# Output projection of a hybrid diffusion layer: row loads spread over the weight units, one gate row, three residual buffers

## The chip, the cores and the metric

The kernel runs on one core of one Trainium2 chip. The metric is the device time of one execution in microseconds (us), from the first to the last instruction and what lies around them; lower is better. TensorE does matrix products, VectorE and ScalarE work on rows, GpSimd helps, and SyncE (SP) issues nearly all transfers between HBM and the on-chip memory, on one queue that 16 DMA engines serve.

## The reference, cut to what matters

One layer for 128 context tokens and 1024 latent tokens of width 2048. Three mixers give `y_a`, `y_b`, `y_c`; the stage of this document is their output projection with the gate, the residual, the first LayerNorm and the modulation for the experts:

```python
sh1, sc1, gt1, sh2, sc2, gt2 = jnp.split(mod[:, None, :], 6, axis=-1)
...
o = jnp.concatenate([y_a, y_b, y_c], axis=-1).astype(x.dtype) @ w_out[l]
x = layer_norm(ALPHA * x + gt1 * o, ln1_g[l], ln1_b[l])
h = x * (1 + sc2) + sh2
m = ec_moe(h, router_w[l], w_gate[l], w_up[l], w_down[l])
```

`gt1`, `sc2` and `sh2` are one row for the context and another for the latents; `ln1_g` and `ln1_b` are one row each.

## The kernel before

The kernel is a row of stages with a barrier between them: modulation, input projection, recurrences, output projection, routing and experts, final norm. Only the output projection is touched.

**Tiles and units.** The 1152 tokens are nine tiles of 128 rows: tile 0 is the context, tiles 1 to 8 the latents. Three tiles make a group. The product runs in 96 weight units `(g, hf, k)`: group g, half hf of the 2048 output columns, slice k of the 2048 inputs, so 32 units a group. A unit loads 128 x 1024 weights (`op_wr`, five buffers) and, in the first half of a group, a slab of 128 x 384 transposed mixer outputs (`op_yr`, four buffers). ScalarE rounds both to the matmul's format (`op_wH`, `op_yH`, the function `high(n)`), VectorE forms the rest (`op_wL`, `op_yL`, `low(n)`), and TensorE multiplies high by high, low by high and high by low: 18 matmuls of 512 columns a unit, in pairs, into six banks. ScalarE and VectorE run two units ahead in the program.

**Row work.** At the end of each half group ScalarE copies the banks to `op_a`. The rows of a finished group then go through `OutputRows` in small pieces (a generator for each engine), one piece per unit of the next group: gate (`op_a` times `op_gt`), res (plus ALPHA times the residual x in `op_x`), then ScalarE's sum and square (which overwrite `op_x`), and VectorE's norm, x1, hs and h2 (again in `op_x`). A tile has six pieces, a group two more ahead; gate and res of the next tile stand in the first two pieces of the tile before. Pieces of group 0 run in units 32 to 51, those of group 1 in units 64 to 83, and those of group 2 after the last unit.

**What sets the order.** Each engine runs its own program in order and waits on semaphores. In SP's program, unit n first waits for `wL_made` n + 1, then issues the weights of unit n + 5; in a first half it then waits for `yL_made` and issues the slab of four units on; then comes its piece of the row work, with waits of its own. `first_loads` issues, behind the first five weights and four slabs, x of tiles 0 and 1, the gate rows of context and latents, the two LayerNorm rows, and the sc and sh rows of the context. In the row work SP writes x1 (to `ACC`) in piece 4 of a tile and h2 in piece 5; behind the h2 of tile 0 it loads sc and sh of the latents, and behind every h2 it waits until that write has landed and loads x of two tiles on into the same buffer.

In the profile the residual x shows as `op_x<-scratch_X`, and the h2 write as `scratch_H<-op_x`.

Of the kernel before, what the change touches and what calls it, by code (L numbers as in the profile page):

```python
# [11 lines left out]
ALU = mybir.AluOpType  # L12
ACT = mybir.ActivationFunctionType
AX = mybir.AxisListType

P = 128
D = 2048
# [3 lines left out]
NT = T // P  # L21
# [207 lines left out]
class RwkvFeatures:  # L229
# [4 lines left out]
    PER = 14  # L234
# [653 lines left out]
class Lru:  # L888
# [4 lines left out]
    PER = 23  # L893
# [1393 lines left out]
class OutputRows:  # L2287


    PRE, PER = 2, 6  # L2290

    def __init__(self, nc, d, s, a, groups):
        self.d, self.a, self.groups = d, a, groups
        self.gt = s.sb("gt", [P, 2, D])
        self.sc, self.sh, self.lg, self.lb = (s.sb(n, [P, D]) for n in ("sc", "sh", "lg", "lb"))
        self.x = s.sb("x", [P, 2, D])
        self.total, self.mean, self.square = (s.sb(n, [P, NT]) for n in ("total", "mean", "square"))
        self.rstd, self.epsc = s.sb("rstd", [P, NT]), s.sb("epsc", [P, 1])
        self.gt_in, self.ln_in, self.eps_set = s.sem("gt_in"), s.sem("ln_in"), s.sem("eps_set")
        self.row_in, self.scaled, self.ln_scaled = s.sem("row_in"), s.sem("scaled"), s.sem("ln_scaled")  # L2300
        self.x_in = [s.sem(f"x_in{i}") for i in range(2)]
        self.x1_out, self.h2_out = ([s.sem(f"{n}{t}") for t in range(NT)] for n in ("x1_out", "h2_out"))
        self.evicted = s.sem("evicted")
        self.act_s = Steps(s.sem("act_s"), "sum mean square root")
        self.dve_done = s.sem("dve_done")
        self.after, self.order = {}, {}
        for i, g in enumerate(groups):
            for j, t in enumerate(g):
                self.after[t] = 4 * g[0] + 2 * len(g) + 2 * (j + 1)
        for nxt, t, v in self.pieces():  # L2310
            names = [(("gate", "res")[v], nxt)] if nxt is not None and v < 2 else []
            if t is not None and v >= 2:
                names += [(x, t) for x in (("inv", "norm"), ("x1",), ("hs",), ("h2",))[v - 2]]
            for x in names:
                self.order[x] = len(self.order) + 1
# [8 lines left out]
                    yield nxt, t, v  # L2324

    def load_x(self, sp, t):
        sp.dma_start(self.x[:, t % 2], self.d["X0"][t * P:(t + 1) * P, :]).then_inc(self.x_in[t % 2], 16)

    def load_rows(self, sp, c):
        for dst, seg in ((self.sc, 4), (self.sh, 3)):  # L2330
            sp.dma_start(dst[:], self.d["MOD"][c, seg * D:(seg + 1) * D].partition_broadcast(P)).then_inc(self.row_in, 16)

    def first_loads(self, sp):
        for t in range(2):
            self.load_x(sp, t)
        for c in range(2):
            sp.dma_start(self.gt[:, c], self.d["MOD"][c, 2 * D:3 * D].partition_broadcast(P)).then_inc(self.gt_in, 16)
        for dst, name in ((self.lg, "ln1_g"), (self.lb, "ln1_b")):
            sp.dma_start(dst[:], self.d[name].partition_broadcast(P)).then_inc(self.ln_in, 16)
        self.load_rows(sp, 0)  # L2340

    def sync(self, sp):
        d, dve_done = self.d, self.dve_done
        for nxt, t, v in self.pieces():
            if t is not None and v == 4:
                sp.wait_ge(dve_done, self.at("x1", t))
                sp.dma_start(d["ACC"][t * P:(t + 1) * P, :], self.a[:, t % 4]).then_inc(self.x1_out[t], 16)
            if t is not None and v == 5:
                sp.wait_ge(dve_done, self.at("h2", t))
                sp.dma_start(d["H2"][t * P:(t + 1) * P, :], self.x[:, t % 2]).then_inc(self.h2_out[t], 16)  # L2350
                if t == 0:
                    self.load_rows(sp, 1)
                if t + 2 < NT:
                    sp.wait_ge(self.h2_out[t], 16)
                    self.load_x(sp, t + 2)
            yield
        for t in range(NT):
            sp.wait_ge(self.x1_out[t], 16)
            sp.wait_ge(self.h2_out[t], 16)
# [4 lines left out]
    def scalar(self, act):  # L2364
        for nxt, t, v in self.pieces():
            if t is not None and v < 2:
                at = lambda n: act.wait_ge(self.act_s.sem, self.act_s.at(n, t))
                col = lambda b: b[:, t:t + 1]
                rows = self.a[:, t % 4]
                if v == 0:  # L2370
                    act.wait_ge(self.dve_done, self.at("res", t))
                    self.act_s.done(act.activation(self.x[:, t % 2], rows, ACT.Copy, accum_out=col(self.total)), "sum")
                    at("sum")
                    self.act_s.done(act.activation(col(self.mean), col(self.total), ACT.Copy, scale=-1.0 / D), "mean")
                else:
                    at("mean")
                    self.act_s.done(act.activation(self.x[:, t % 2], rows, ACT.Square, bias=col(self.mean), accum_out=col(self.square)), "square")
                    at("square")
                    if t == 0:
                        act.wait_ge(self.eps_set, 1)  # L2380
                    self.act_s.done(act.activation(col(self.rstd), col(self.square), ACT.Sqrt, bias=self.epsc[:, 0:1], scale=1.0 / D), "root")
            yield

    def vector(self, dve):
        for nxt, t, v in self.pieces():
            at = lambda n, t: dve.wait_ge(self.dve_done, self.at(n, t))
            done = lambda ins: ins.then_inc(self.dve_done, 1)
            if nxt is not None and v < 2:
                a, x = self.a[:, nxt % 4], self.x[:, nxt % 2]
                if v == 0:  # L2390
                    dve.wait_ge(self.evicted, self.after[nxt])
                    dve.wait_ge(self.gt_in, 32)
                    done(dve.tensor_tensor(a, a, self.gt[:, min(nxt, 1)], ALU.mult))
                else:
                    dve.wait_ge(self.x_in[nxt % 2], 16 * (nxt // 2 + 1))
                    at("gate", nxt)
                    done(dve.scalar_tensor_tensor(a, x, ALPHA, a, ALU.mult, ALU.add))
            if t is not None and v >= 2:
                a, x, col = self.a[:, t % 4], self.x[:, t % 2], lambda b: b[:, t:t + 1]
                if v == 2:  # L2400
                    dve.wait_ge(self.act_s.sem, self.act_s.at("root", t))
                    done(dve.reciprocal(col(self.rstd), col(self.rstd)))
                    if t == 0:
                        dve.wait_ge(self.ln_in, 32)
                        for par in (self.lg, self.lb):
                            dve.tensor_scalar(par[:], par[:], ALPHA, None, ALU.mult).then_inc(self.ln_scaled, 1)
                        dve.wait_ge(self.ln_scaled, 2)
                    done(dve.scalar_tensor_tensor(a, a, col(self.mean), self.lg[:], ALU.add, ALU.mult))
                if v == 3:
                    at("norm", t)  # L2410
                    done(dve.scalar_tensor_tensor(a, a, col(self.rstd), self.lb[:], ALU.mult, ALU.add))
                if v == 4:
                    at("x1", t)
                    if t < 2:
                        dve.wait_ge(self.row_in, 32 * (t + 1))
                        if t:
                            at("hs", 0)
                        dve.tensor_scalar(self.sc[:], self.sc[:], 1.0, 1.0 / ALPHA, ALU.add, ALU.mult).then_inc(self.scaled, 1)
                        dve.wait_ge(self.scaled, t + 1)
                    done(dve.tensor_tensor(x, a, self.sc[:], ALU.mult))  # L2420
                if v == 5:
                    at("hs", t)
                    done(dve.tensor_tensor(x, x, self.sh[:], ALU.add))
            yield


def output_projection(nc, d):
# [5 lines left out]
    with ExitStack() as stack:  # L2433
# [27 lines left out]
        def _(sp):  # L2461
# [8 lines left out]
                load_w(n)  # L2470
                load_y(n)
            load_w(NY)
            rows.first_loads(sp)
            side = Paced(rows.sync(sp))
            for n in range(NU):
                if n + RAW < NU:
                    sp.wait_ge(wL_made, n + 1)
                    load_w(n + RAW)
                m = y_unit(n)
                if m is not None and m + NY < KT * len(groups):  # L2480
                    sp.wait_ge(yL_made, m + 1)
                    load_y(m + NY)
                side.upto(due[n])
            side.finish()

# [775 lines left out]
```

## Time and profile before

| | us |
|---|---|
| median of 3 runs | 4745.49 |
| lowest and highest run | 4743.0 and 4746.87 |
| the profiled execution | 4746.69 |
| its span, first to last instruction | 4744.9 |

The page of the profile gives TensorE 87% busy, VectorE 54%, ScalarE 39%. In its 40 slices of 118.6 us the output projection, from 2536 to 3010 us, begins in the slice from 2491 on (TensorE at 6 tenths) and fills the three behind it (at 9); the slice from 2965 to 3084 (at 5) holds its end, in which TensorE has nothing left, and the start of the routing. The page's chain of waits covers only the last part of the program and does not reach back to this stage, so it is read from the list of waits of this stretch and from the timeline. A line of the timeline has the start, the duration, the engine, the line and operation, output and inputs by the program's names, the number of instructions, and in brackets the idle time of the engine ahead of it and what ended that. SPq is SP's queue; PE is TensorE, DVE VectorE, ACT ScalarE.

### The profile page before, as it was taken

To read this page: it belongs to the slowest core of one execution; us is meant where nothing else is said; L and a number is where in the kernel's file an instruction comes from. 1 tells how busy PE (TensorE), PEld (TensorE's weight loads), DVE (VectorE), ACT (ScalarE), POOL (GpSimd) and SP (SyncE) were. 2 spreads that over 40 slices of the span, in tenths; PEclk is the share of its full clock that TensorE was granted. 3 is DMA by queue.
4 is the path that set the end of the run, shared out by engine and by line. 5 is a ranking of instruction groups with operands and counts; after the bars stand their busy time and mean duration, and the time that the engine had idled before them with its cause. 6 is when DMAs were issued, how large, how long until landed. Compare 5 with 4: busy or idle time off the path is not lost. (4 is left out here: it accounts for less than half of the span.)

```text
span 4744.9 us, 90345 instructions
## 1 busy us (share of the span) xinstructions
PE 4112.4 (87%) x39565; PEld 3433.4 (72%) x39565; DVE 2558.3 (54%) x3168; ACT 1869.7 (39%) x2320; POOL 408.6 (9%) x395
## 2 busy tenths in 40 slices
PE   4499999999975898799966999539999999999993
PEld 0499999999965566688855877527777777777772
DVE  2500045444446455465575556476676666667675
ACT  0211133333332544333343444215555555555555
POOL 0300011111110111101000000000010001001100
PEclk7699999999987999899977999669999999999996
DMA  8622233333335766433146465618889888888886
GB/s 320 217 70 65 70 102 110 115 111 110 111 96 148 238 219 231 111 93 97 55 159 242 141 239 183 216 62 288 297 293 302 299 286 296 304 287 301 297 288 254
DMA packets 599111, 915.74 MB, mean 193 GB/s; under 512 B 156898, under 2 KB 366462, under 8 KB 574638
## 3 DMA queue, kind: packets, MB, share of 16 engines
q1 hardware_dynamic: 559276, 831.24, 51.6%
q0 software_dynamic: 9216, 37.75, 3.2%
q10 hardware_dynamic: 30228, 40.98, 2.7%
q8 instruction: 313, 5.13, 0.4%
q14 instruction: 78, 0.64, 0.0%
HBM read 772.16 MB, written 137.68 MB: 192 GB/s over the span
## 5 line engine op out<-in xcount | busy, mean ns | idle before, releaser
L3017 DVE TENSOR_TENSOR ex_lo<-moe_raw,ex_hi 128x2048 fp32r<-128x2048 f32 x384 | 879.9, 2292 | 414.4 <-ACT ex_hi L2963 414.3
L2963 ACT ACTIVATE ex_hi<-moe_raw 128x2048 fp32r<-128x2048 f32 x384 | 735.9, 1917 | 608.8 <-PE ex_bank L2905 386.9
L794 PE MATMUL feat_acc<-proj_hH,feat_wH 128*128 128x384 f32 x2112 | 717.5, 340 | 17.9 <-DVE feat_wL L763 10.4
L794 PE MATMUL feat_acc<-proj_hH,feat_wL 128*128 128x384 f32 x2112 | 708.0, 335 | 0.0
L794 PE MATMUL feat_acc<-proj_hL,feat_wH 128*128 128x384 f32 x2112 | 708.0, 335 | 0.0
L763 DVE TENSOR_TENSOR feat_wL<-proj_raw,feat_wH 128x1024 fp32r<-128x1024 f32 (+1 forms) x88 | 106.7, 1214 | 578.4 <-ACT feat_wH L731 578.3
L794 PEld LDWEIGHTS feat_acc<-proj_hH,feat_wH 128*128 128x128 f32 x2112 | 397.8, 188 | 24.0 <-DVE feat_wL L763 10.8
L794 PEld LDWEIGHTS feat_acc<-proj_hL,feat_wH 128*128 128x128 f32 x2112 | 397.9, 188 | 0.0
L794 PEld LDWEIGHTS feat_acc<-proj_hH,feat_wL 128*128 128x128 f32 x2112 | 397.8, 188 | 0.0
L2905 PE MATMUL ex_bank<-ex_hi,ex_xH 128*128 128x512 f32 x1024 | 328.0, 402 | 13.3 <-DVE ex_lo L3017 11.8
L731 ACT ACTIVATE feat_wH<-proj_raw 128x1024 fp32r<-128x1024 f32 (+1 forms) x88 | 91.8, 1044 | 612.7 <-PE feat_acc L794 610.5
L2905 PE MATMUL ex_bank<-ex_lo,ex_xH 128*128 128x512 f32 x1024 | 317.0, 391 | 0.0
L2905 PE MATMUL ex_bank<-ex_hi,ex_xL 128*128 128x512 f32 x1024 | 316.4, 390 | 0.0
L2905 PEld LDWEIGHTS ex_bank<-ex_hi,ex_xH 128*128 128x128 f32 x1024 | 184.4, 188 | 82.6 <-issue 27.2
L2927 PE MATMUL ex_bank<-moe_raw,ex_xce 128*32 128x256 f32 x4096 | 234.3, 380 | 0.0
L2905 PEld LDWEIGHTS ex_bank<-ex_lo,ex_xH 128*128 128x128 f32 x1024 | 192.5, 188 | 41.6
L2905 PEld LDWEIGHTS ex_bank<-ex_hi,ex_xL 128*128 128x128 f32 x1024 | 192.7, 188 | 41.4
L2503 PE MATMUL op_bank<-op_wH,op_yH 128*128 128x512 f32 x576 | 180.5, 395 | 32.0 <-DVE op_yL L2554 32.0
L2549 DVE TENSOR_TENSOR op_wL<-op_wr,op_wH 128x1024 fp32r<-128x1024 f32 x96 | 117.0, 1223 | 160.8 <-ACT op_wH L2515 160.3
L2927 PEld LDWEIGHTS ex_bank<-moe_raw,ex_xce 128*32 128x32 f32 x4096 | 126.5, 110 | 99.5 <-issue 22.5
L2503 PE MATMUL op_bank<-op_wL,op_yH 128*128 128x512 f32 x576 | 179.9, 394 | 0.0
L2503 PE MATMUL op_bank<-op_wH,op_yL 128*128 128x512 f32 x576 | 179.1, 393 | 0.0
(489 smaller groups left out, 6819.5 us busy)
## 6 DMA issues: line engine op xcount, KB each, us to landing
moe_raw<-in_w_gate SPq DMA_DIRECT2D x256, 512.0 KB, 7.0
moe_raw<-in_w_up SPq DMA_DIRECT2D x256, 512.0 KB, 9.3
moe_raw<-in_w_down SPq DMA_DIRECT2D x256, 512.0 KB, 7.0
md_slab<-in_w_mod SPq DMA_DIRECT2D x64, 1024.0 KB, 5.9
op_wr<-in_w_out SPq DMA_DIRECT2D x96, 512.0 KB, 5.4
proj_raw<-in_w_in SPq DMA_DIRECT2D x86, 512.0 KB, 3.7
mod_slab<-in_w_mod SPq DMA_DIRECT2D x8, 4096.0 KB, 30.9
scratch_FEAT<-feat_out ACTq DMA_DIRECT2D x43, 576.0 KB
```

Of the source, the lines that this page charges most:

```text
L731: act.activation(wH[:, part, :, 0:width(n)], raw[:, part, :, 0:width(n)], ACT.Copy).then_inc(high, 1)
L763: dve.tensor_tensor(wL[:, part, :, 0:m], raw[:, part, :, 0:m], wH[:, part, :, 0:m], ALU.subtract).then_inc(low, 1)
L794: last = pe.matmul(acc[n % 2][:, g, 0:SEG], a[:, part, t, :], b[:, k, cols], start=k == 0 and j == 0, stop=k == KT - 1 and j == 2)
L2503: last = pe.matmul(bank[i][b][:], lhs(y), w[:, n % NS, 512 * b:512 * (b + 1)], start=k == 0 and j == 0, stop=k == KT - 1 and j == 2)
L2549: dve.tensor_tensor(wL[:, n % NS], wr[:, n % RAW], wH[:, n % NS], ALU.subtract).then_inc(wL_made, 1)
L2905: last = pe.matmul(main(ph)[b][:], m[:, k, :], w[:, slot, a, 512 * b:512 * (b + 1)], start=i == 0 and a == 0 and j == 0, stop=i == top and ...
L2927: last = pe.matmul(ctx(ph)[32 * j:32 * j + 32, 0:256], x, raw[:, n % NRAW, a, 256 * j:256 * (j + 1)], start=i == 0 and a == 0, stop=i == t ...
L2963: act.activation(hi[:, n % NS], raw[:, n % NRAW], ACT.Copy).then_inc(hi_made, 1)
L3017: dve.tensor_tensor(lo[:, n % NS], raw[:, n % NRAW], hi[:, n % NS], ALU.subtract).then_inc(lo_made, 1)
```

## The change

`first_loads` becomes a generator. SP takes its next step in units 4, 6, 8 and so on, behind the unit's weight and slab: x of tile 0, gate of the context, x of tile 1, the two LayerNorm rows one by one, sc and sh together, x of tile 2. `op_gt` holds one row instead of two; the latents' gate row is loaded in SP's second piece, in unit 33, behind a wait for gate of tile 0. `op_x` has three buffers instead of two. The x load of tile t + 2 stands in piece 2 of tile t, behind a wait for the h2 write of tile t - 1, instead of in piece 5 behind the h2 write of tile t.

```diff
-    PRE, PER = 2, 6
+    PRE, PER, NX = 2, 6, 3
...
-        self.gt = s.sb("gt", [P, 2, D])
-        self.x = s.sb("x", [P, 2, D])
+        self.x = s.sb("x", [P, self.NX, D])
...
+    def load_gate(self, sp, c):
+        sp.dma_start(self.gt[:], self.d["MOD"][c, 2 * D:3 * D].partition_broadcast(P)).then_inc(self.gt_in, 16)
+
     def first_loads(self, sp):
-        for t in range(2):
-            self.load_x(sp, t)
-        for c in range(2):
-            sp.dma_start(self.gt[:, c], self.d["MOD"][c, 2 * D:3 * D].partition_broadcast(P)).then_inc(self.gt_in, 16)
+        self.load_x(sp, 0)
+        yield
+        self.load_gate(sp, 0)
+        yield
+        self.load_x(sp, 1)
+        yield
         for dst, name in ((self.lg, "ln1_g"), (self.lb, "ln1_b")):
             sp.dma_start(dst[:], self.d[name].partition_broadcast(P)).then_inc(self.ln_in, 16)
+            yield
         self.load_rows(sp, 0)
+        yield
+        self.load_x(sp, 2)
+        yield
...
         for nxt, t, v in self.pieces():
+            if nxt == 0 and v == 1:
+                sp.wait_ge(dve_done, self.at("gate", 0))
+                self.load_gate(sp, 1)
+            if t and v == 2 and t + self.NX - 1 < NT:
+                sp.wait_ge(self.h2_out[t - 1], 16)
+                self.load_x(sp, t + self.NX - 1)
...
                 if t == 0:
                     self.load_rows(sp, 1)
-                if t + 2 < NT:
-                    sp.wait_ge(self.h2_out[t], 16)
-                    self.load_x(sp, t + 2)
...
                 if v == 0:
                     dve.wait_ge(self.evicted, self.after[nxt])
-                    dve.wait_ge(self.gt_in, 32)
-                    done(dve.tensor_tensor(a, a, self.gt[:, min(nxt, 1)], ALU.mult))
+                    dve.wait_ge(self.gt_in, 16 * (min(nxt, 1) + 1))
+                    done(dve.tensor_tensor(a, a, self.gt[:], ALU.mult))
...
-            rows.first_loads(sp)
+            late = rows.first_loads(sp)
...
                     load_y(m + NY)
+                if n >= NY and n % 2 == 0:
+                    next(late, None)
                 side.upto(due[n])
```

SP at the start of the stage, before: behind the fifth weight load come all eight row loads (`x2` is two of a kind), then the weights and slab of the first unit in the loop.

```order
L2464 DMA op_wr<-in_w_out 128x1024
L2327 DMA op_x<-scratch_X 128x2048 x2
L2337 DMA op_gt<-scratch_MOD 128x2048 x2
L2339 DMA op_lg<-in_ln_g 128x2048
L2339 DMA op_lb<-in_ln_b 128x2048
L2331 DMA op_sc<-scratch_MOD 128x2048
L2331 DMA op_sh<-scratch_MOD 128x2048
L2464 DMA op_wr<-in_w_out 128x1024
```

Now (from the slab of unit 3's step on), one row load behind every second weight and slab:

```order
L2480 DMA op_yr<-scratch_YT 128x384
L2476 DMA op_wr<-in_w_out 128x1024
L2480 DMA op_yr<-scratch_YT 128x384
L2326 DMA op_x<-scratch_X 128x2048
L2476 DMA op_wr<-in_w_out 128x1024
L2480 DMA op_yr<-scratch_YT 128x384
L2476 DMA op_wr<-in_w_out 128x1024
L2480 DMA op_yr<-scratch_YT 128x384
L2333 DMA op_gt<-scratch_MOD 128x2048
```

Weights and slabs have moved ahead of the row loads.

SP in the row work of tile 0, units 39 and 40, before (`scratch_H` is the h2 write):

```order
L2350 DMA scratch_H<-op_x 128x2048
L2331 DMA op_sc<-scratch_MOD 128x2048
L2331 DMA op_sh<-scratch_MOD 128x2048
L2327 DMA op_x<-scratch_X 128x2048
L2464 DMA op_wr<-in_w_out 128x1024
L2468 DMA op_yr<-scratch_YT 128x384
```

and now:

```order
L2365 DMA scratch_H<-op_x 128x2048
L2330 DMA op_sc<-scratch_MOD 128x2048
L2330 DMA op_sh<-scratch_MOD 128x2048
L2476 DMA op_wr<-in_w_out 128x1024
L2480 DMA op_yr<-scratch_YT 128x384
L2476 DMA op_wr<-in_w_out 128x1024
L2480 DMA op_yr<-scratch_YT 128x384
L2476 DMA op_wr<-in_w_out 128x1024
L2480 DMA op_yr<-scratch_YT 128x384
L2326 DMA op_x<-scratch_X 128x2048
```

The x load, then of tile 2 and now of tile 3, has moved from ahead of the slab of unit 44 to behind three weights and slabs.

SP at the end of the stage, before, where the last seven weight loads are followed by the row work of group 2:

```order
L2464 DMA op_wr<-in_w_out 128x1024 x7
L2347 DMA scratch_ACC<-op_a 128x2048
L2350 DMA scratch_H<-op_x 128x2048
L2327 DMA op_x<-scratch_X 128x2048
L2347 DMA scratch_ACC<-op_a 128x2048
```

and now:

```order
L2476 DMA op_wr<-in_w_out 128x1024 x7
L2326 DMA op_x<-scratch_X 128x2048
L2362 DMA scratch_ACC<-op_a 128x2048
L2365 DMA scratch_H<-op_x 128x2048
L2362 DMA scratch_ACC<-op_a 128x2048
```

The x load of tile 8 has moved from behind the h2 write of tile 6 to ahead of its x1 write.

## Rows read from the trace of the kernel before

**Rows 1.** Waits, 2530 to 3020 us: waiter, releaser: us in total, times, longest.

```profile
ACT op_yH L2522 <- DMA op_yr<-scratch_YT: 44.6, 12, 21.0
...
PE op_bank L2503 <- DVE op_yL L2554: 32.0, 3, 15.4
...
DVE op_a L2397 <- DMA op_x<-scratch_X: 18.2, 3, 8.5
```

**Rows 2.** Timeline around the first stop of TensorE in the stage (start, us, engine).

```profile
2547.25 2.14 SPq L2468 DMA_DIRECT2D op_yr<-scratch_YT  x1
...
2560.11 0.61 PE L2503 MATMUL op_bank<-op_wL,op_yH 128*128 128x512 f32 x2
2560.56 0.61 PE L2503 MATMUL op_bank<-op_wH,op_yL 128*128 128x512 f32 x2
...
2571.09 0.52 ACT L2522 ACTIVATE op_yH<-op_yr 128x384 fp32r<-128x384 f32 x1 [20.99 <-DMA op_yr<-scratch_YT]
...
2572.35 1.19 PE L2503 MATMUL op_bank<-op_wH,op_yH 128*128 128x512 f32 x2 [11.17 <-DVE op_yL L2554]
...
2577.61 0.65 PE L2503 MATMUL op_bank<-op_wH,op_yH 128*128 128x512 f32 x2
```

**Rows 3.** Timeline of SP behind h2 of tile 0.

```profile
2725.83 0.32 SPq L2350 DMA_DIRECT2D scratch_H<-op_x  x1
...
2726.67 0.91 SPq L2331 DMA_DIRECT2D op_sh<-scratch_MOD  x1
...
2730.70 0.33 SPq L2327 DMA_DIRECT2D op_x<-scratch_X  x1
...
2731.56 0.45 SPq L2468 DMA_DIRECT2D op_yr<-scratch_YT  x1
```

**Rows 4.** Timeline around the stop of TensorE at unit 44.

```profile
2737.67 0.61 PE L2503 MATMUL op_bank<-op_wH,op_yL 128*128 128x512 f32 x2
2739.69 2.29 DVE L2397 SCALAR_TENSOR_TENSOR op_a<-op_x,op_a 128x2048 f32<-128x2048 f32 x1 [8.47 <-DMA op_x<-scratch_X]
2741.47 0.52 ACT L2522 ACTIVATE op_yH<-op_yr 128x384 fp32r<-128x384 f32 x1 [13.88 <-DMA op_yr<-scratch_YT]
...
2743.03 0.55 DVE L2554 TENSOR_TENSOR op_yL<-op_yr,op_yH 128x384 fp32r<-128x384 f32 x1
...
2743.73 1.19 PE L2503 MATMUL op_bank<-op_wH,op_yH 128*128 128x512 f32 x2 [5.45 <-DVE op_yL L2554]
...
2748.68 0.63 PE L2503 MATMUL op_bank<-op_wH,op_yH 128*128 128x512 f32 x2
...
2755.90 0.55 DVE L2554 TENSOR_TENSOR op_yL<-op_yr,op_yH 128x384 fp32r<-128x384 f32 x1
```

**Rows 5.** Timeline of VectorE behind the last matmul: res and norm of tile 8.

```profile
2984.27 2.29 DVE L2397 SCALAR_TENSOR_TENSOR op_a<-op_x,op_a 128x2048 f32<-128x2048 f32 x1 [6.43 <-DMA op_x<-scratch_X]
...
2995.91 2.33 DVE L2408 SCALAR_TENSOR_TENSOR op_a<-op_a,op_mean,op_lg 128x2048 f32<-128x2048 f32 x1
```

**Rows 6.** Stretches: us; busy of PE, PEld, DVE, ACT, POOL; PEclk, DMA share, GB/s.

```profile
2550.00:2560.00 10.00, 10.00 (x46) 8.29 (x45) 1.23 (x1) 0.10 (x1) 0.00 (x0) 1.00 1.01 421
...
2600.00:2620.00 20.00, 20.00 (x90) 16.57 (x89) 7.54 (x8) 6.20 (x8) 0.00 (x0) 1.00 0.52 168
```

**Rows 7.** Timeline of VectorE: gate of tile 0 and gate of tile 1.

```profile
2693.04 2.29 DVE L2393 TENSOR_TENSOR op_a<-op_a,op_gt 128x2048 f32<-128x2048 f32 x1
...
2700.65 2.29 DVE L2393 TENSOR_TENSOR op_a<-op_a,op_gt 128x2048 f32<-128x2048 f32 x1
```

**Rows 8.** Issue to landing of the loads into op_x, then of those into op_sc.

```profile
DMA to landing us min/median/max: 3.8/3.9/5.0
...
DMA to landing us min/median/max: 7.0/14.8/22.6
```

**Rows 9.** Stretches in and behind the stop of TensorE at unit 44.

```profile
2738.00:2740.00 2.00, 0.28 (x2) 0.00 (x0) 0.31 (x1) 0.00 (x0) 0.00 (x0) 1.00 1.00 302
...
2742.00:2744.00 2.00, 0.27 (x1) 0.30 (x2) 2.00 (x4) 1.66 (x3) 0.00 (x0) 0.50 1.05 418
```

More of the change, by code:

```diff
@@ L2287 @@
 class OutputRows:
-    PRE, PER = 2, 6
+    PRE, PER, NX = 2, 6, 3
     def __init__(self, nc, d, s, a, groups):
         self.d, self.a, self.groups = d, a, groups
-        self.gt = s.sb("gt", [P, 2, D])
-        self.sc, self.sh, self.lg, self.lb = (s.sb(n, [P, D]) for n in ("sc", "sh", "lg", "lb"))
-        self.x = s.sb("x", [P, 2, D])
+        self.gt, self.sc, self.sh, self.lg, self.lb = (s.sb(n, [P, D]) for n in ("gt", "sc", "sh", "lg", "lb"))
+        self.x = s.sb("x", [P, self.NX, D])
         self.total, self.mean, self.square = (s.sb(n, [P, NT]) for n in ("total", "mean", "square"))
@@ L2300, in __init__ @@
         self.row_in, self.scaled, self.ln_scaled = s.sem("row_in"), s.sem("scaled"), s.sem("ln_scaled")
-        self.x_in = [s.sem(f"x_in{i}") for i in range(2)]
+        self.x_in = [s.sem(f"x_in{i}") for i in range(self.NX)]
         self.x1_out, self.h2_out = ([s.sem(f"{n}{t}") for t in range(NT)] for n in ("x1_out", "h2_out"))
@@ L2326, in load_x @@
     def load_x(self, sp, t):
-        sp.dma_start(self.x[:, t % 2], self.d["X0"][t * P:(t + 1) * P, :]).then_inc(self.x_in[t % 2], 16)
+        sp.dma_start(self.x[:, t % self.NX], self.d["X0"][t * P:(t + 1) * P, :]).then_inc(self.x_in[t % self.NX], 16)
     def load_rows(self, sp, c):
@@ L2349, in sync @@
                 sp.wait_ge(dve_done, self.at("h2", t))
-                sp.dma_start(d["H2"][t * P:(t + 1) * P, :], self.x[:, t % 2]).then_inc(self.h2_out[t], 16)
+                sp.dma_start(d["H2"][t * P:(t + 1) * P, :], self.x[:, t % self.NX]).then_inc(self.h2_out[t], 16)
                 if t == 0:
                     self.load_rows(sp, 1)
-                if t + 2 < NT:
-                    sp.wait_ge(self.h2_out[t], 16)
-                    self.load_x(sp, t + 2)
             yield
@@ L2371, in scalar @@
                     act.wait_ge(self.dve_done, self.at("res", t))
-                    self.act_s.done(act.activation(self.x[:, t % 2], rows, ACT.Copy, accum_out=col(self.total)), "sum")
+                    self.act_s.done(act.activation(self.x[:, t % self.NX], rows, ACT.Copy, accum_out=col(self.total)), "sum")
                     at("sum")
@@ L2376, in scalar @@
                     at("mean")
-                    self.act_s.done(act.activation(self.x[:, t % 2], rows, ACT.Square, bias=col(self.mean), accum_out=col(self.square)), "square")
+                    self.act_s.done(act.activation(self.x[:, t % self.NX], rows, ACT.Square, bias=col(self.mean), accum_out=col(self.square)), "square")
                     at("square")
@@ L2388, in vector @@
             if nxt is not None and v < 2:
-                a, x = self.a[:, nxt % 4], self.x[:, nxt % 2]
+                a, x = self.a[:, nxt % 4], self.x[:, nxt % self.NX]
                 if v == 0:
                     dve.wait_ge(self.evicted, self.after[nxt])
-                    dve.wait_ge(self.gt_in, 32)
-                    done(dve.tensor_tensor(a, a, self.gt[:, min(nxt, 1)], ALU.mult))
+                    dve.wait_ge(self.gt_in, 16 * (min(nxt, 1) + 1))
+                    done(dve.tensor_tensor(a, a, self.gt[:], ALU.mult))
                 else:
-                    dve.wait_ge(self.x_in[nxt % 2], 16 * (nxt // 2 + 1))
+                    dve.wait_ge(self.x_in[nxt % self.NX], 16 * (nxt // self.NX + 1))
                     at("gate", nxt)
@@ L2398, in vector @@
             if t is not None and v >= 2:
-                a, x, col = self.a[:, t % 4], self.x[:, t % 2], lambda b: b[:, t:t + 1]
+                a, x, col = self.a[:, t % 4], self.x[:, t % self.NX], lambda b: b[:, t:t + 1]
                 if v == 2:
```

## The prediction

> **What bounds the kernel now.** I read three views of the output projection (2536 to 3010 us): its list of waits, then the timeline around each wait of TensorE, then the busy shares and clock in short stretches. The list shows that TensorE waits for nothing there but the low half of a y slab, three times, the first of them the unavoidable start; behind that stand the y loads for ScalarE and the x loads for VectorE [rows 1]. So the stage is bound by TensorE, except where a transfer comes late, and by VectorE once TensorE is through.
>
> A pair of matmuls starts every 0.45 us (2560.11 and 2560.56 [rows 2]); a unit is 9 pairs, 4.08 us. Three losses stand beside that.
>
> First loss, start. The y load for unit 4 is issued at 2547.25 behind the eight row loads and is converted at 2571.09 [rows 2]. TensorE stands still for 11.17 us, and when it resumes its clock is at the lower of its two levels (1.2 of 2.4 GHz): six pairs take 2577.61 - 2572.35 = 5.26 us where 6 x 0.453 = 2.72 would do, 2.54 more. Together 13.7 us.
>
> Second loss, middle. SP issues h2 of tile 0, sc and sh of the latents at 2725.83 to 2726.67, waits for the h2 write, issues x2 at 2730.70 and only then the slab for unit 44 at 2731.56 [rows 3]. x2 holds VectorE until 2739.69, the slab holds ScalarE until 2741.47, TensorE idles 5.45 us, and six pairs then take 2748.68 - 2743.73 = 4.95 us, 2.23 over 2.72 [rows 4]. Together 7.7 us.
>
> Third loss, tail. After the last matmul VectorE alone sets the end, and waits 6.43 us for x8 [rows 5].
>
> **The change part by part.** *Start.* The eight loads (1024 KB, 1.05 MB each) leave the front; from unit 4 on one goes out in every second unit, sc and sh together. SP reaches unit n only when low(n) is made, and that follows TensorE, so they cannot bunch. Two units move 2 x (0.524 + 0.197) = 1.44 MB. With weights and slabs alone the queue moved 168 GB/s at a share of 0.52 [rows 6], which is 323 GB/s when full, so this takes 4.5 us. A row load in a full queue (421 GB/s [rows 6]) takes 2.5 us. That is 7.0 us of the 8.16 that two units last. Only sc and sh together overshoot, 9.5 against 8.16, by 1.3 us; a slab goes out four units (16.3 us) before its conversion, and 1.3 us more on its 4 us is covered. The cover would be gone below some 260 GB/s (rival four). TensorE should run through units 0 to 31: -13.7. The three tenths of a microsecond that SP takes per issue lie in the 4 us of a unit.
>
> *Gate row.* One buffer instead of two: SP now waits in unit 33 for gate of tile 0, then loads the latents' row. Behind SP in this wait is only the weight and slab issue of unit 34, some 3 us later than before (2695.3 instead of 2692.7), of its 16 us of lead. VectorE waits for the row before gate of tile 1. Gate of tile 0 ends at 2693.04 + 2.29 = 2695.33 and gate of tile 1 starts at 2700.65 [rows 7], 5.3 us for issue and load. x loads in a quiet queue landed in 3.8 to 5.0 us, the slower row load (second sc, behind a write) in 7.0 [rows 8]. I take 0, since the queue is quiet there as for the x loads; the bound is 2695.4 + 7.0 - 2700.65 = 1.7 us late. Such lateness would pass on whole: VectorE has no gap from here to h2 of tile 0, on which SP's next slab waits.
>
> *Middle.* x2 is loaded in unit 16, so VectorE's 8.47 us wait goes, and SP no longer waits for the h2 write there. What is late next is the slab of unit 44. SP still issues h2, sc and sh ahead of it from 2725.8 on, and they keep the queue full until past 2731.56, so that issuing the slab at 2728 does not pull it ahead; only the 1.05 MB of x2 in front of it go, 2.5 us. It lands at 2741.47 - 2.5 = 2739.0; ScalarE 0.52, VectorE 0.55 and hand-over bring TensorE back at about 2740.3. TensorE ended at 2738.28 (2737.67 + 0.61 [rows 4]), so 2.0 us of waiting stay. From the end of this slab's low half, VectorE needs 12.87 us to the end of that three units on (2743.58 to 2756.45 [rows 4]), TensorE 12.24; the slow pairs covered that before, now it is 0.6 us of wait. The bounds for what stays are 0 (the slab lands by 2737) and the whole 7.7; I take 2.7, from the row of the slab itself, with no slow pairs, since the clock was still full in the stretch in which TensorE had stopped (1.00 from 2738 to 2740, 0.50 from 2742 [rows 9]). Gain -5.0.
>
> *Tail.* x8 is issued two pieces into tile 6 behind an h2 write that landed long before, so res of tile 8 follows gate at once: -6.43. Behind it VectorE goes on without a gap up to the norm of tile 8 at 2995.91 [rows 5] and would do so 6.43 us earlier, as ScalarE's statistics for tile 8 move along with res. The x loads of tiles 3 to 7 go out earlier too, with no wait of TensorE behind them now: nothing.
>
> *Sum:* 13.7 + 5.0 + 6.4 = 25.1 us. A barrier follows the stage, so this should reach the end. From the profiled execution's own time, 4746.69 (span 4744.9), it gives 4721.6; that execution lies 1.2 above the median 4745.49, against which the forecast is 4720.4.
>
> **The rivals.** *One: a short stop drops the clock too.* If TensorE resumes unit 44 at the lower level after 2 us as it did after 5.45, six pairs cost 2.23 us again [rows 4], and the gain is 22.9: 4722.6. For it: both long stops ended at the lower level. Against it: rows 9. [...]
>
> *Two: the middle stays as it was.* If the slab of unit 44 lands as late as before (h2, sc and sh set it alone), the 7.7 us stay, and a late gate row would add up to 1.7: gain 20.1 to 18.4, 4725.4 to 4727.1. For it: SP is still blocked until 2725.8. Against: x2, weights and slab landed one behind the other.
>
> *Three: the change doesn't do what it says at the start.* If each row load still holds up a slab so that the 13.7 us are only moved to units 4 to 17, 11.4 are left: 4734.1. Against: 7.0 of 8.16 us.
>
> *Four, slower: the row loads starve units 4 to 17.* They need 18.1 MB (14 weights, 12 slabs, 8 rows) in 57.1 us, plus about 12 us of lead: 262 GB/s is enough. If rows, weights and slabs mixed move slower, TensorE waits once per row load and takes up to seven slow starts at 2.3 us. The change would break even when queue lateness and slow starts make 25.1 us, 9 + 16, which is 18.1 MB in 78 us, 232 GB/s. At 200 GB/s it is 90.5 - 69 = 21.5, plus 16, less 25.1: 12.4 us slower, 4757.9. Against: 421 GB/s with exactly these loads in the queue [rows 6].
>
> **How the numbers follow.** Forecast 0.62, time 4720.4; rival one 0.12; two 0.12; three 0.08; four 0.03; and 0.03 that an event which does not move holds the next stage, so nothing changes. The range takes in the forecast, rivals one and two, a middle without any wait (27.8 gained) and the spread of the runs (4743.0 to 4746.87): 4743.0 - 27.8 = 4715, 4746.9 - 18.4 = 4728.5; so 4714 to 4729, which leaves out 0.14. A measurement of this kernel can tell about 0.2%, 9.5 us, from no change. Faster by more: forecast, one, two and half of three (4734 lies near the bound 4736), 0.90; within: the rest of three and the unmoved 0.07; slower 0.03.
>
> **What would show it.** Right: TensorE without a gap from unit 0 to unit 43, one stop of about 2 us at unit 44, the clock at full level behind it, res of tile 8 right behind gate of tile 8, last matmul of the stage some 18.7 us earlier and the next stage 25 us earlier. Wrong: a slab wait of ScalarE in the first 20 units, a wait of VectorE at gate of tile 1, a stop of 5 us at unit 44, or a later stage that grows by what this one gives.

## The result and the profile after

| | kernel before | changed kernel |
|---|---|---|
| median, us | 4746.87 (9 runs, 4742.21 to 4750.07) | 4725.43 (9 runs, 4712.45 to 4741.35) |
| ratio | | 0.9965, 95% interval 0.995 to 0.9979 |
| profiled execution | 4746.69, span 4744.9 | 4712.45, span 4710.4 |

The ratio makes the change worth 16.6 us (0.0035 x 4746.87), with an interval of 10.0 to 23.7. That is faster by more than 0.2%, and less than the 25.1 of the forecast. The median lies inside the range of 4714 to 4729; the time by the ratio, 4746.87 x 0.9965 = 4730.3, lies 1.3 above it.

The two profiled executions differ by 34.5 us of span, more than any of this. The output projection begins 9.7 us earlier in the changed kernel (2526.08 against 2535.81), before any changed instruction has run: the second part of the recurrences, the same code in both kernels, took 582.0 us in one profile and 595.2 in the other. Over all profiles below it took 582 to 607. So a stage's own length is compared here, and whole kernels by their timed runs alone.

The output projection, from its first weight load to the next stage's ident load, took 474.9 us before and 450.9 after: 24.0 less.

The list of waits of the changed kernel over the stage, where [rows 1] had 44.6 us for ScalarE, 32.0 for TensorE and a row on VectorE waiting for x:

```profile
ACT op_yH L2536 <- DMA op_yr<-scratch_YT: 19.8, 8, 12.0
...
PE op_bank L2517 <- DVE op_yL L2568: 17.8, 2, 15.5
```

VectorE's row for x is gone, and of TensorE's three waits two are left: the start of the stage and one more. The timeline at the start (compare [rows 2]):

```profile
2532.83 1.19 PE L2517 MATMUL op_bank<-op_wH,op_yH 128*128 128x512 f32 x2 [15.47 <-DVE op_yL L2568]
...
2541.77 0.53 ACT L2536 ACTIVATE op_yH<-op_yr 128x384 fp32r<-128x384 f32 x1 [0.75 <-DMA op_yr<-scratch_YT]
```

The slab of unit 4, which held ScalarE for 20.99 us, holds it for 0.75. In the stretches behind that, in which the row loads now go out (columns as in [rows 6]), TensorE is busy throughout at the full clock while the queue is nearly full:

```profile
2550.00:2560.00 10.00, 10.00 (x45) 8.27 (x45) 3.53 (x5) 3.34 (x5) 0.00 (x0) 1.00 0.93 335
2560.00:2570.00 10.00, 10.00 (x46) 8.26 (x45) 4.53 (x6) 4.02 (x6) 0.00 (x0) 1.00 0.90 306
```

The timeline where the gate row is loaded a second time (compare [rows 7]):

```profile
2671.61 0.33 SPq L2333 DMA_DIRECT2D op_gt<-scratch_MOD  x1
...
2676.91 2.28 DVE L2405 TENSOR_TENSOR op_a<-op_a,op_gt 128x2048 f32<-128x2048 f32 x1
```

The load landed 4.6 us after its issue, at 2676.2, and gate of tile 1 starts with no wait recorded.

The timeline behind h2 of tile 0 (compare [rows 3, 4]):

```profile
2702.09 0.32 SPq L2365 DMA_DIRECT2D scratch_H<-op_x  x1
...
2704.96 0.65 SPq L2480 DMA_DIRECT2D op_yr<-scratch_YT  x1
...
2713.93 0.61 PE L2517 MATMUL op_bank<-op_wH,op_yL 128*128 128x512 f32 x2
...
2715.60 0.52 ACT L2536 ACTIVATE op_yH<-op_yr 128x384 fp32r<-128x384 f32 x1 [11.96 <-DMA op_yr<-scratch_YT]
...
2716.86 0.70 PE L2517 MATMUL op_bank<-op_wH,op_yH 128*128 128x512 f32 x2 [2.32 <-DVE op_yL L2568]
...
2721.28 0.62 PE L2517 MATMUL op_bank<-op_wH,op_yH 128*128 128x512 f32 x2
```

The slab of unit 44 goes out 2.9 us behind h2 where it went out 5.7 behind, TensorE stops for 2.32 us where it stopped for 5.45, and six pairs then take 2721.28 - 2716.86 = 4.42 us, 1.70 over 2.72. The clock is the cause; a stretch there, with the granted clock third from the end:

```profile
2718.00:2720.00 2.00, 2.00 (x6) 1.52 (x5) 2.00 (x2) 1.69 (x3) 0.00 (x0) 0.50 0.99 410
```

The tail, VectorE for tile 8, and the first load of the routing stage (compare [rows 5]):

```profile
2948.16 2.28 DVE L2405 TENSOR_TENSOR op_a<-op_a,op_gt 128x2048 f32<-128x2048 f32 x1
2950.56 2.29 DVE L2409 SCALAR_TENSOR_TENSOR op_a<-op_x,op_a 128x2048 f32<-128x2048 f32 x1
...
2962.20 2.33 DVE L2420 SCALAR_TENSOR_TENSOR op_a<-op_a,op_mean,op_lg 128x2048 f32<-128x2048 f32 x1
...
2976.60 0.32 SPq L2615 DMA_DIRECT2D rt_h<-scratch_H  x1
```

Res follows gate at once. The stage had done what the sum said, within about a microsecond. The question was why the timed runs show less.

### The profile page after: what moved, and what is told of

Read it like the earlier page. It is cut to its first block and busy times, and to the rows that moved or that the text cites. A ratio compares the mean times of both kernels' runs of the same rounds, so it can differ in the third digit from the quotient of the medians.

```text
span 4710.4 us, 90345 instructions
## 1 busy us (share of the span) xinstructions
PE 4096.7 (87%) x39565; PEld 3421.0 (73%) x39565; DVE 2557.9 (54%) x3168; ACT 1868.5 (40%) x2320; POOL 408.6 (9%) x395
## 5 line engine op out<-in xcount | busy, mean ns | idle before, releaser
L794 PEld LDWEIGHTS feat_acc<-proj_hH,feat_wH 128*128 128x128 f32 x2112 | 397.9, 188 | 23.9 <-DVE feat_wL L763 10.8
```

The source lines that it names most:

```text
L794: last = pe.matmul(acc[n % 2][:, g, 0:SEG], a[:, part, t, :], b[:, k, cols], start=k == 0 and j == 0, stop=k == KT - 1 and j == 2)
```

## The experiments

The expectations, written before each run, number four theories. **One**: the change acts inside the stage only, and the rest of the difference is chance. **Two**: some of the gain is given back behind the stage. **Three**: the row loads collide with weights and slabs. **Four**, formed after the first profiles: the routing stage has a short and a long course, the kernel before nearly always falls into the short one, and the changed kernel does not. Lengths of routing that they count "from the first load" are counted here, in all kernels alike, from its second, the ident load, 0.4 us later (in e7_rw_first its third, 1.4 us behind the h load).

All lengths in one table (us). "Routing" runs from its ident load to the first load of the experts, "rise" is the time from that ident load to the first rise of TensorE's granted clock, read from stretches of half a microsecond. "Timed" is the median of the timed runs, with their number.

| kernel | projection | routing | experts | rise | timed | ratio (95%) |
|---|---|---|---|---|---|---|
| before | 474.9 | 148.7 | 1526.0 | 10.67 | 4746.87 (9) | |
| t1_before | 475.0 | 148.7 | 1523.7 | 10.52 | 4748.84 (1) | |
| t2_before | 474.5 | 148.8 | 1526.9 | 10.62 | 4762.85 (1) | |
| changed | 450.9 | 148.8 | 1525.0 | 10.50 | 4725.43 (9) | 0.9965 (0.995 to 0.9979) |
| e1_after_again | 450.9 | 148.9 | 1526.2 | 10.78 | 4729.96 (8) | 0.9962 (0.9949 to 0.9975) |
| t3_after | 449.8 | 164.6 | 1521.0 | 8.63 | 4728.0 (1) | |
| t4_after | 449.8 | 161.3 | 1523.7 | 8.93 | 4732.6 (1) | |
| e2_start_only | 460.8 | 151.9 | 1525.9 | 10.96 | 4737.27 (12) | 0.9981 (0.997 to 0.9991) |
| e3_rest_only | 464.9 | 148.8 | 1526.2 | 10.77 | 4744.12 (12) | 0.9995 (0.9982 to 1.0009) |
| e4_rows_later | 446.8 | 167.4 | 1523.3 | 11.38 | 4726.35 (12) | 0.996 (0.9946 to 0.9974) |
| e5_two_first | 448.1 | 148.8 | 1521.6 | 10.5 | 4720.5 (6) | 0.995 (0.9932 to 0.9968) |
| e6_three_first | 448.2 | 155.0 | 1523.2 | 9.78 | 4724.62 (1) | |
| e7_rw_first | 476.7 | 150.8 | 1523.0 | 9.33 | 4745.86 (1) | |
| e8_before_two | 476.0 | 158.1 | 1528.4 | 9.47 | 4757.69 (12) | 1.0025 (1.0011 to 1.0039) |

In the last four kernels the loads that now go out ahead of ident lie in "projection". The stages not listed, the recurrences' scatter apart, agree to about 3 us.

**The changed kernel again** (e1_after_again, nothing edited).

> The changed kernel unaltered, profiled a second time. Theory one (the change acts in the output projection alone, and executions differ by what TensorE's clock does in other stages): from the first weight load of the projection to the first load of the routing stage 449 to 452 us (474.5 before, 450.5 in the first profile), the part behind it 1734 +- 4 us, and the start of the projection anywhere between 2520 and 2545. Theory two (part of the gain is given back behind the stage): the part behind it 1738 us or more, the stage 450. Theory three (the row loads collide with weights and slabs in some executions): the stage itself varies, 455 to 470 us, with a stop of TensorE in units 4 to 17.

The stage gave the same 450.9, and the timed runs the same ratio. Taking the 17 timed runs of the changed kernel together and the 40 of the kernel before beside the first four, the means are 4727.6 and 4745.7: 18.1 us less, with a standard error of about 2. The stage gives 24. So about 6 us are missing, more than chance explains.

**The start alone** (e2_start_only), from the kernel before: the eight loads spread over the units, two gate rows and two x buffers kept.

```
+            self.load_x(sp, c)
+            yield
...
-            rows.first_loads(sp)
+            late = rows.first_loads(sp)
...
+                if n >= NY and n % 2 == 0:
+                    next(late, None)
```

> Only the spreading of the first row loads, one per second unit from unit 4 on (both gate rows among them, two x buffers, x loaded behind the h2 write as before). Theory one: the first stop of TensorE goes, 13.7 us, the stop at unit 44 (about 5.5 us and slow pairs) and the 6.4 us wait for x8 stay; stage 460 to 462 us. Theory three: stage 465 us or more, with stops in units 4 to 17. Time: 4746.9 - 13.7 = 4733 by theory one.

Its list of waits over the stage:

```profile
PE op_bank L2508 <- DVE op_yL L2559: 20.6, 2, 15.6
...
DVE op_a L2400 <- DMA op_x<-scratch_X: 17.7, 3, 8.1
```

The projection is 474.9 - 460.8 = 14.1 us shorter, for which the sum had 13.7; VectorE's waits for x stay. The means of the timed runs differ from those 40 by 8.6 only.

**The rest alone** (e3_rest_only), from the changed kernel: the eight loads bunched at the front again, one gate row and three x buffers kept.

```
-            late = rows.first_loads(sp)
+            for _ in rows.first_loads(sp):
+                pass
...
-                if n >= NY and n % 2 == 0:
-                    next(late, None)
```

> Everything but the spreading: one gate row, three x buffers with loads a tile ahead, and all first row loads at the front as before (x2 in the place of the second gate row). Theory one: the first stop of about 11 us stays, the stop at unit 44 is 2.3 us, the wait for x8 is gone; stage 463 to 465 us, 10 us less than before. If the parts hid one another, the two halves together would give less than 24 us.

Its list of waits over the stage:

```profile
ACT op_yH L2535 <- DMA op_yr<-scratch_YT: 41.0, 11, 20.9
...
PE op_bank L2516 <- DVE op_yL L2567: 28.7, 3, 15.6
```

The slab of unit 4 is late as before, VectorE waits for x no more, and the stage is 10.0 us shorter: 6.3 in the tail and 3.7 in the middle. The two halves add up, 14.1 + 10.0 = 24.1 for 24.0. But this half's timed runs show no difference that can be told from zero (a mean of 4.0 less). Again some 6 us are missing; this half's one profile has the short routing, so where they went was not seen here.

**The latents' rows a tile later** (e4_rows_later), from the changed kernel: sc and sh of the latents are loaded in tile 1 instead of ahead of the slab of unit 44.

```
+            if t == 1 and v == 2:
+                self.load_rows(sp, 1)
...
-                if t == 0:
-                    self.load_rows(sp, 1)
```

> The changed kernel with the latents' sc and sh rows loaded three weight units later (unit 42 instead of 39, ahead of x3). If the 2.3 us that TensorE still stops at unit 44 come from these two loads ahead of the slab, as the forecast's step on the middle says, the stop goes and with it the slow pairs behind it: stage 446 to 448 us, 3 to 4 us less than the changed kernel. If the h2 write alone or SP's wait for h2 sets the slab, the stop stays at 1.5 to 2.5 us and the stage at 450.

Its list of waits over the stage has only the start left for TensorE:

```profile
PE op_bank L2517 <- DVE op_yL L2568: 15.5, 1, 15.5
```

That settles the cause of the stop in the middle: without the two row loads in front of the slab there is none. The stage takes 446.8, 28.1 less than before, which is all of the 13.7 + 7.7 + 6.4 = 27.8 that the prediction counted as lost. Yet the timed runs are no faster than the changed kernel's (4726.35). In this profile routing took 167.4 us instead of 148.7.

**More profiles** of both kernels (t1_before, t2_before, t3_after, t4_after, nothing edited), for the length of routing.

> The kernel before, profiled again. So far one profile each shows the routing stage (from its first load to the first load of the experts) at 148.7 us before and at 148.8 to 167.4 in the changed ones, with TensorE's clock at half level throughout the long one, and the second part of the recurrences at 582 to 599.5. Theory one (both vary by chance alike in every kernel): routing of the kernel before comes out at 149 or at 152 to 167 with the same frequency as that of the changed kernel. Theory four (the kernel before falls nearly always into the short routing, the changed one does not): 149 us again here; recurrences anywhere from 582 to 600.

> The same once more, as a third profile of the kernel before: by theory four routing 149 us, by theory one 149 to 167 us; output projection 475 us by both.

> The changed kernel, third profile. Output projection 450 to 452 us by every theory. Theory four: routing is longer than 149 us in part of its executions, so that the mean over three or four profiles is some 6 us above that of before, which is what the 17 timed runs lack of the 24 us. Theory one: as often short as before.

> The changed kernel, fourth profile: as the third. The sum of the terms (projection 451, routing 149 to 167, recurrences' second part 582 to 600, everything else within 2 us of the first profile) must give its span.

The kernel before has 148.7, 148.7 and 148.8; the changed kernel has 148.8 and 148.9, and then 164.6 and 161.3. The first 60 us of routing in three stretches, of the changed kernel's first profile (148.8 us):

```profile
2977.00:2997.00 20.00, 14.12 (x109) 14.02 (x109) 4.80 (x10) 5.14 (x9) 1.39 (x1) 0.74 0.80 249
2997.00:3017.00 20.00, 20.00 (x140) 19.85 (x139) 6.42 (x18) 4.68 (x12) 0.00 (x0) 0.74 0.42 138
3017.00:3037.00 20.00, 20.00 (x117) 19.91 (x117) 4.44 (x13) 3.12 (x8) 0.00 (x0) 0.62 0.77 275
```

and of t3_after (164.6 us):

```profile
2981.00:3001.00 20.00, 14.18 (x96) 13.92 (x96) 4.81 (x10) 5.14 (x9) 1.41 (x1) 0.67 0.79 249
3001.00:3021.00 20.00, 20.00 (x97) 19.85 (x96) 4.29 (x12) 3.12 (x8) 0.00 (x0) 0.50 0.26 92
3021.00:3041.00 20.00, 20.00 (x96) 19.85 (x96) 4.29 (x12) 3.12 (x8) 0.00 (x0) 0.50 0.29 97
```

Same code and no idle TensorE in the second and third stretch, but a granted clock of 0.50 throughout instead of 0.74 and 0.62, and 97 matmuls in a stretch where the other run has 140. What differs between the two profiles inside the projection is the stop in the middle. The timeline there in t3_after:

```profile
2721.87 0.70 PE L2517 MATMUL op_bank<-op_wH,op_yH 128*128 128x512 f32 x2 [2.02 <-DVE op_yL L2568]
...
2724.71 0.62 PE L2517 MATMUL op_bank<-op_wH,op_yH 128*128 128x512 f32 x2
...
2734.74 0.70 PE L2517 MATMUL op_bank<-op_wH,op_yH 128*128 128x512 f32 x2 [0.35 <-DVE op_yL L2568]
```

Six pairs take 2.84 us here: the clock did not fall. It fell in the two profiles whose projection took 450.9 and whose routing was short, and did not in the two with 449.8 and a long routing. The stops were 2.32 and 2.19 us in the first two (and 2.06 in e3_rest_only, where the clock fell too), 2.02 and 1.82 in the others.

**Routing begun a little later** (e5_two_first and e6_three_first), from e4_rows_later: two (or all three) of the small loads that routing issues later go out ahead of its first load. In e5_two_first:

```
+            sp.dma_start(col[:], d["moe_col"]).then_inc(moe_in, 16)
+            sp.dma_start(ones[:], d["ones"][0:E, :]).then_inc(moe_in, 16)
...
-            for dst, name in ((rep, "moe_rep"), (col, "moe_col")):
-                sp.dma_start(dst[:], d[name]).then_inc(moe_in, 16)
-            sp.dma_start(ones[:], d["ones"][0:E, :]).then_inc(moe_in, 16)
+            sp.dma_start(rep[:], d["moe_rep"]).then_inc(moe_in, 16)
```

> e4 with the routing's two small loads (col and ones, needed later anyway) issued ahead of its first h load, so that TensorE's work there starts about 0.9 us later; nothing else is changed. In the profiles with a routing of 148.7 to 148.9 us the clock there first rises 10.5 to 10.8 us behind the first load, in the longer ones (151.9 to 167.4) at 8.6 to 8.9 or 11.0 to 11.4, and in e4 at 11.4. Theory four (the routing's length hangs on how its start falls against the clock's changes, and the projection's stops had set that start): here the rise comes at 10.5 behind the h load, the routing takes 149 to 150 us with the delay counted in, projection 447, and the median of the runs is about 28 us below before, 4717. Theory one (chance): routing 149 to 167 as often as in the changed kernel, median 4724 to 4728.

> e4 with all three small loads (rep, col, ones) ahead, a start about 1.3 us later: by theory four the clock first rises about 10.1 us behind the h load, which no profile has shown yet; routing 149 to 151 us if the short ones reach that far, otherwise 160 to 167. Projection 447.

The same first stretches of routing in e4_rows_later:

```profile
2988.80:3008.80 20.00, 14.22 (x83) 14.14 (x83) 4.11 (x9) 5.24 (x9) 1.44 (x1) 0.59 0.69 220
3008.80:3028.80 20.00, 20.00 (x97) 19.92 (x97) 4.20 (x12) 2.77 (x8) 0.00 (x0) 0.50 0.31 106
```

and in e5_two_first:

```profile
2976.80:2996.80 20.00, 14.13 (x109) 14.12 (x109) 4.81 (x10) 5.14 (x9) 0.43 (x1) 0.74 0.79 248
2996.80:3016.80 20.00, 20.00 (x140) 19.84 (x139) 6.43 (x18) 4.68 (x12) 0.00 (x0) 0.74 0.41 138
```

With its h load issued 0.9 us later, routing is 18.6 us shorter in these two profiles, and the timed runs are the fastest of all kernels here: 4720.5, a ratio of 0.995 (the expectation had 4717). Its interval overlaps that of e4_rows_later and of the changed kernel, so it is the best version by its median only. The two profiles also lie far apart among the timed runs of their kernels: 4741.15 is the second slowest of twelve for e4_rows_later, 4708.5 the fastest of six for e5_two_first, while the medians differ by 5.9. With all three loads ahead, 1.3 us, routing took 155.0 in its one profile, which neither branch of its expectation had.

**Routing's weight ahead** (e7_rw_first), from the kernel before: the load of rw goes out ahead of h and ident.

> The kernel before with nothing changed but the routing's router weights loaded first, so that TensorE starts there up to 0.8 us earlier. Theory four: the clock's first rise, 10.6 us behind the first load in all three profiles of before, moves against that start into the stretch of the long ones, and the routing, which starts sooner, ends later: 152 to 167 us instead of 148.7. Theory one, or one by which the projection's own stops cost or save the time: 148 us. Projection 475.

The edit did not bring TensorE's start forward, as the expectation had it. Behind rw, h went out 0.4 us and ident 1.9 us later, and TensorE needs all three: its first matmul came 11.7 us behind the issue of the last h2 write, where it came 11.2 behind in the kernel before. Routing took 150.8 us, 2.1 more. So this run is one more small delay, and an earlier start stays untested. The one time taken, 4745.86, is that of the kernel before.

**The same 0.9 us in the kernel before** (e8_before_two): the edit of e5_two_first, made on the kernel before.

> The kernel before with nothing changed but the routing's two small loads (col and ones) issued ahead of its first h load: the same shift of about 0.9 us that e5 made in e4, here at a routing that was short in all three profiles of before. Theory four: the clock's first rise moves from 10.6 to 9.7 us behind the first h load, next to e6 (9.78, routing 155.0): routing 153 to 157 us, projection 475 plus 0.9, median of the runs 4748 to 4753. Theory one, or one by which issuing these loads first is good by itself (as it seemed in e5): routing 148.7 as before and median 4741 to 4746.

The first stretches of its routing:

```profile
3012.00:3032.00 20.00, 14.06 (x112) 14.04 (x112) 4.81 (x10) 5.14 (x9) 0.51 (x1) 0.76 0.79 257
3032.00:3052.00 20.00, 20.00 (x111) 19.90 (x112) 4.91 (x16) 4.08 (x11) 0.00 (x0) 0.59 0.35 122
3052.00:3072.00 20.00, 20.00 (x97) 19.85 (x96) 4.24 (x12) 2.73 (x8) 0.00 (x0) 0.50 0.46 152
```

and those of the kernel before without it:

```profile
3010.70:3030.70 20.00, 14.18 (x108) 14.16 (x109) 4.81 (x10) 5.14 (x9) 1.39 (x1) 0.73 0.78 246
3030.70:3050.70 20.00, 20.00 (x139) 19.83 (x138) 6.42 (x18) 4.68 (x12) 0.00 (x0) 0.74 0.42 141
3050.70:3070.70 20.00, 20.00 (x117) 19.91 (x117) 4.46 (x13) 3.12 (x8) 0.00 (x0) 0.62 0.80 276
```

Here the same edit does the opposite: routing goes from 148.7 to 158.1, and the kernel is 12 us slower (0.0025 x 4745), far more than the 0.9 us that the edit itself costs. Both went the way theory four expected, and a little further (153 to 157 and 4748 to 4753). This is the run that decides. If the two loads helped or hurt by themselves, they would do so in both kernels. They shift the start, and whether the shift helps depends on where the start stood. In the timed runs the loss here is clear of noise; the gain from e4_rows_later to e5_two_first is not, and rests on the two profiles.

## Why the prediction was right, and where it was not

**Start: right.** 13.7 forecast, 14.1 measured in e2_start_only, 0.4 of it from a stop at unit 44 of 5.03 us for 5.45; in the changed kernel TensorE runs from unit 0 to unit 43 without a wait. Rivals three and four fall with that: in the stretches shown the queue was at 0.90 to 0.93 of its time and still delivered each slab in time for TensorE.

**Gate row: right.** 0 forecast, within bounds to 1.7; the row landed in 4.6 us, and VectorE shows no wait.

**Middle: right in what is late next, and half right in its price.** What stays is the slab of unit 44 behind sc and sh, as e4_rows_later shows by taking them away. The stop was 2.0 us in the forecast, 1.82 to 2.32 in four profiles. The step "with no slow pairs" held in two of four profiles. In t3_after and t4_after the later wait that it named is there too, 0.35 and 0.37 us for 0.6. In the other two the clock fell all the same, as rival one had it, and the six pairs cost 1.70. The Trainium skill ("TensorE: Matmul & The Clock Gate", section "HAM oscillation — how this bites in real kernels") tells of waits for data, longer than this stop, that sent the clock back to half, so that the next matmuls started cold. Here a stop of 2.32 us did the same, and one of 2.02 us in t3_after did not: its six pairs took 2.84 us. The gain in the middle was 7.7 - 2.32 - 1.70 = 3.7 us in the changed kernel's first profile, for 5.0 forecast.

**Tail: right.** 6.43 forecast, 6.3 measured from the last matmul to the ident load, and res of tile 8 stands right behind gate.

**The sum of the stage**: 25.1 forecast; 474.9 less 450.9 and 449.8, so 24.0 and 25.1, measured.

**The step that failed is "A barrier follows the stage, so this should reach the end."** It took the later stages as lasting the same whenever they begin, and routing does not. In the four profiles of the changed kernel it took 148.8, 148.9, 164.6 and 161.3 us, 7.2 more on average than before, and the experts behind it 1.5 less (1524.0 against 1525.5). So 24.5 (the mean gain of the stage) - 5.7 = 18.8 us should be seen, and the timed runs show 18.1; with two short and two long courses in four profiles, so close an agreement is partly luck. Theory one, chance alone, does not give e8_before_two; theory three would show in the projection, and the projection is as forecast. Two and four together stand. The prediction did name, among the signs of being wrong, a later stage that grows by what this one gives, but gave it no price and no place in the range. That the median of the timed runs lies in the range all the same is luck: the margin there was meant for the middle and the spread.

Shown: that routing's length depends on where its start falls, to about a microsecond (e4 to e5, before to e8, in opposite directions), and that the clock is all that differs in it. From routing's first matmul to the first load of the experts, in the kernel before:

```profile
3016.52:3159.42 142.90, 73.57 (x447) 71.87 (x447) 83.70 (x155) 15.24 (x37) 0.00 (x0) 0.58 0.33 118
```

and in e4_rows_later:

```profile
2994.58:3156.23 161.65, 92.31 (x447) 90.44 (x447) 83.79 (x155) 15.34 (x37) 0.00 (x0) 0.51 0.29 104
```

The same 447 matmuls keep TensorE busy 18.7 us longer, which is what this stretch has grown, 18.75. Its time at the full clock is 23.9 us in the first and 3.4 in the second. Counted from the first matmul and not from the ident load, the lengths of all profiles fall into an order:

| kernels | first matmul to first rise, us | first matmul to the experts, us |
|---|---|---|
| t3_after | 2.8 | 158.8 |
| t4_after | 3.1 | 155.4 |
| e8_before_two | 3.5 | 152.2 |
| e6_three_first | 3.9 | 149.1 |
| e7_rw_first | 4.5 | 146.0 |
| before, t1_before, t2_before, changed, e1, e3, e5 | 4.6 to 4.9 | 142.9 |
| e2_start_only | 5.2 | 146.1 |
| e4_rows_later | 5.6 | 161.7 |

So a good start lies 4.6 to 4.9 us ahead of the first rise.

The traces also show why the kernel before lay there. The first rise in routing came 273.07 us behind the last rise in the projection in all six profiles with the long stop at unit 44, 266.24 in the three with a short stop that ended at the lower clock, and 447.15 in the five in which the clock had stayed up since the start of the stage. Routing's first matmul came 267.9 to 269.5, 261.3 to 261.6 and 441.5 to 444.3 us behind that same rise. The rise kept its step with the earlier one, and only the work moved against it. A slow restart at unit 44 thus fixes how the rest of the stage falls against the clock: in the seven profiles with one and with routing's code unchanged, routing began 4.6 to 5.2 us ahead of the rise, and in the three without one (t3_after, t4_after, e4_rows_later) at 2.8, 3.1 and 5.6. Open: what decides whether a short stop ends at the lower clock, of which there are five cases only, and how often the changed kernel takes the long course, which is known from four profiles only.

## What to carry to other kernels

When a stage is shortened, the lengths of the stages behind it belong in the sum, since one in which TensorE works at the edge of its two clock levels can give part of the gain back. Compare stage lengths over several profiles of each kernel, and whole kernels by their timed runs: here one profiled execution alone showed 34.5 us of difference, 24 of it from the change. And where a small shift of a stage's start moves the time by ten times its own size, try the shift itself as an experiment, on both kernels.

## What was not expected of the hardware

The same routing code took 148.7 to 167.4 us, its TensorE never idle in the stretches compared, by the granted clock alone: 97 or 140 matmuls in 20 us at a mean of 0.50 or 0.74. Two small loads, 0.9 us ahead of that stage, made one kernel 12 us slower, and in another the stage was 18.6 us shorter with them in the one profile of each. In six profiles the clock's first rise in that stage came 273.07 us behind its last rise in the stage before, within 0.01 us, while the first matmul moved by 1.6. A stop of TensorE of 1.8 to 2.3 us, at the same place in the same program, was followed by the lower clock in two executions and by the full clock in two. And the second part of the recurrences, unchanged in all kernels, took from 582.0 to 606.5 us, more of a scatter than the whole effect studied here.
